# Splits two tiles ahead at the end of a projection, and the RWKV state chain inside every level

### Which function is being tuned?

```python
xn = rms_norm(h, norm_mix_pre)
z = xn @ w_in                                   # RWKV part and GLA part
y_rwkv = rwkv7_mixer(z_rwkv, ...)               # token shift, then two scans
y_gla = gla_mixer(z_gla, ...)
    qkv = silu(centred_dwconv(qkv, conv_w))     # three taps over tokens
    log_a = log_sigmoid(a_lo @ a_up + a_b) / 16
    o = gla_chunked(forward) + flip(gla_chunked(flipped))
h = h + rms_norm(concat([y_rwkv, y_gla]) @ w_out)
...
mod = silu(c) @ ada_w + ada_b                   # 6 x 1024 values, for the second block
# one step of the RWKV scan
S = S * w_t + (S @ -kk_t) b_t + v_t k_t ;  y_t = S @ r_t
```

### Which lines change?

In the first projection the order of the last tiles changes, splits of the last three tiles are issued two ahead on ScalarE and, for one of them, on VectorE. GpSimd gives the key scaling to VectorE and takes one tap of the last full tile from ScalarE. The exponential before the key scaling moves one step later. Modulation pieces are shared out anew over the steps of the first projection, and the products of the last two groups run after the last tile of the second projection. In `rwkv_mix` TensorE and VectorE run the state chain between a level's masks and its second half at every level, ScalarE copies `u0` ahead of level 2's copies, and VectorE drains the scores one level later.

```diff
@@ -38,7 +38,7 @@
 TOK = BLK + HALO
 NT_G, NT_R = 13, 14
 FULL_G, FULL_R = 7, 9
-ORDER_G = [0, 1, 2, 3, 7, 4, 8, 5, 9, 6, 10, 11, 12]
+ORDER_G = [0, 1, 2, 3, 7, 4, 8, 5, 6, 9, 10, 11, 12]
 ORDER_R = [0, 1, 2, 3, 4, 9, 5, 10, 6, 11, 7, 8, 12, 13]
 DECAY = float(np.exp(-0.5))
 LEVELS = [1, 2, 4, 8, 16, 32, 64]
@@ -298,6 +298,7 @@
 
         SQUARE_AT = list(range(7)) + [1]
         CONVS = [n for n in range(NT_G) if 1 <= ORDER_G[n] < 9]
+        LAST_FULL = CONVS[-1]
         GATES = [n for n in range(NT_G) if ORDER_G[n] >= 9]
         sums_of_rest = acc[:, 0, 2, WB * HB:WB * HB + rest]
 
@@ -380,6 +381,8 @@
                 for b in blocks(n):
                     ins = act.activation(blend_of(n)[:, b], x[:, b, 0:BLK], ACT.Copy, scale=taps[:, t - 1, 0, b:b + 1])
                 ins.then_inc(before_made, 1)
+                if n == LAST_FULL:
+                    return
                 if nth:
                     act.wait_ge(blended, nth)
                 for b in blocks(n):
@@ -424,7 +427,10 @@
                 act.activation(by_token[:, at:at + src.shape[-1]], src, ACT.Sqrt, bias=eps(core, EPS_RMS), scale=1.0 / D
                                ).then_inc(rooted, 1)
             for s in range(2, NT_G + 3):
-                w.split_high(act, s + 1)
+                if s <= LAST_FULL + 1:
+                    w.split_high(act, s + 1)
+                if s > LAST_FULL:
+                    w.split_high(act, s + 2)
                 if s == 2:
                     act.wait_ge(around, 1)
                     act.wait_ge(share_made, 2)
@@ -444,7 +450,7 @@
                     act.activation(sizes[:, :, :], sizes[:, :, :], ACT.Exp, scale=-1.0).then_inc(exp_made, 1)
                     act.wait_ge(exp_made, 1)
                     act.activation(sizes[:, :, :], sizes[:, :, :], ACT.Ln, bias=1.0).then_inc(log_made, 1)
-                if s == 9:
+                if s == 10:
                     act.wait_ge(suffix, 1)
                     act.activation(to_end, to_end, ACT.Exp, scale=1 / 16).then_inc(suffix_exp, 1)
 
@@ -453,10 +459,13 @@
             pool.wait_ge(drained, 1)
             x = with_halo(0)
             pool.tensor_tensor(in_blocks(lora[:, :]), x[:, :, 0:BLK], x[:, :, 2:HB], ALU.add).then_inc(around, 1)
-            pool.wait_ge(suffix_exp, 1)
-            pool.wait_ge(shaped, 2)
-            pool.tensor_tensor(zs[:, 0:2], zs[:, 0:2], to_end, ALU.mult).then_inc(k_scaled, 1)
-            pool.wait_ge(k_scaled, 1)
+            pool.wait_ge(loaded, LOADS)
+            pool.wait_ge(drained, LAST_FULL + 1)
+            pool.wait_ge(blended, convs_before(LAST_FULL))
+            x, t = with_halo(LAST_FULL), ORDER_G[LAST_FULL]
+            for b in blocks(LAST_FULL):
+                ins = pool.tensor_scalar(after[:, b], x[:, b, 2:HB], taps[:, t - 1, 1, b:b + 1], None, ALU.mult)
+            ins.then_inc(after_made, 1)
 
         @block.vector
         def _(dve):
@@ -541,7 +550,7 @@
             dve.wait_ge(recip, 2)
             dve.wait_ge(share_made, 2)
             for s in range(1, NT_G + 2):
-                if s >= 2:
+                if 2 <= s != LAST_FULL + 2:
                     w.split_low(dve, s + 1)
                 if s - 1 < NT_G:
                     drain(s - 1)
@@ -550,6 +559,8 @@
                     mix_first()
                 if s - 2 in CONVS:
                     conv(s - 2)
+                if s == LAST_FULL + 1:
+                    w.split_low(dve, s + 2)
                 if 3 <= s < 5:
                     least_of(2 * s - 6)
                 if s < NT_G:
@@ -573,6 +584,9 @@
                     dve.tensor_scalar(zw[:, 0:2], zw[:, 0:2], 0.125, None, ALU.mult).then_inc(q_scaled, 1)
                 if 8 <= s < 12:
                     window_sum(s - 8)
+                if s == 12:
+                    dve.wait_ge(suffix_exp, 1)
+                    dve.tensor_tensor(zs[:, 0:2], zs[:, 0:2], to_end, ALU.mult).then_inc(k_scaled, 1)
 
         @block.tensor
         def _(pe):
@@ -1036,10 +1050,10 @@
 
 
 
-    BESIDE_ATTENTION, BESIDE_RWKV = [2] + [1] * 3 + [2, 2] + [1] * 7, [2, 3, 3, 3, 3, 2, 3, 2, 3, 2, 3, 3, 0, 0]
+    BESIDE_ATTENTION, BESIDE_RWKV = [2, 1, 1, 1, 2, 3, 0, 2, 2, 1, 1, 0, 0], [2, 3, 3, 3, 3, 2, 3, 2, 3, 2, 3, 3, 0, 0]
     EARLY, EARLY_SLOTS, LATE_SLOTS = sum(BESIDE_ATTENTION), 3, 5
     ENDS = np.cumsum([0] + BESIDE_ATTENTION + BESIDE_RWKV).tolist()
-    GROUPS = 6
+    GROUPS, LAST = 6, (4, 5)
 
     def __init__(self, core, ctx, dram_ada, c, mod, rows):
 
@@ -1099,7 +1113,7 @@
     def products_after(self, pe, beside):
 
         for m in self.pieces(beside):
-            if m % KD == KD - 1:
+            if m % KD == KD - 1 and m // KD not in self.LAST:
                 self.product(pe, m // KD)
 
     def take(self, dve):
@@ -1306,7 +1320,8 @@
                     modulation.products_after(pe, NT_G + s - 1)
                 if 6 <= s < 6 + HEAD_PAIRS:
                     key_norms(s - 6)
-            modulation.products_after(pe, NT_G + NT_R - 1)
+            for g in modulation.LAST:
+                modulation.product(pe, g)
 
 
 def rwkv_prepare(core, decay_in, lora, zk, cum, kk, b, dram, norms, lora_w, lora_a):
@@ -1710,13 +1725,15 @@
                         nv_out(t)
                         if f is not None:
                             v_out(f)
+                    if s is not None and n == 2:
+                        u_out(s, 0)
                     if has_levels and n < 5:
                         for d in two:
                             act.wait_ge(*pe_level.by(f"xx{n}_{d}", t))
                             act.copy(joined(t, n, d), products_of(4 * CH, d).rearrange("p k (b s) -> p k b s", s=2 ** n)
                                      ).then_inc(*act_level(f"x{n}_{d}"))
-                    if s is not None and n in (2, 5):
-                        u_out(s, (n - 2) // 3)
+                    if s is not None and n == 5:
+                        u_out(s, 1)
                     if n == 3 and later is not None:
                         exps(later)
                 if f is not None:
@@ -2033,12 +2050,10 @@
                             front_nv(t)
                             if f is not None:
                                 front_v(f)
-                    if s is not None and n >= 4:
+                    if s is not None:
                         state_part(s, n)
                     if has_levels:
                         level_xx(t, n)
-                    if s is not None and n < 4:
-                        state_part(s, n)
                     if f is not None:
                         if n in (1, 2):
                             front_beta(f, n - 1)
@@ -2177,16 +2192,14 @@
                 for n in levels:
                     if has_levels:
                         masks_of(t, n)
+                    if f is not None and n > 1:
+                        front_out(f, ("beta0", "beta1", "kappa0", "kappa1")[n - 2])
                     if f is not None and n == 5:
                         front_x(f)
-                    if s is not None and n >= 4:
+                    if s is not None:
                         state_part(s, n)
                     if has_levels:
                         inverse_of(t, n)
-                    if s is not None and n < 4:
-                        state_part(s, n)
-                    if f is not None and n < 5:
-                        front_out(f, ("beta0", "beta1", "kappa0", "kappa1")[n - 1])
                 if s is None:
                     return
                 state_out(s, 1)
```

### What does the profiler show before the change?

How to read it: one execution, slowest core, us unless ns; L and a number is a source line. 1 busy time by engine, 2 the same in 40 slices (tenths; PEclk the granted TensorE clock), 3 DMA queues, 4 the chain that set the end, 5 groups by cost and what they waited for, 6 DMA issues and landing times. The chain is left out here.

```text
span 975.1 us, 25570 instructions; the slowest of 8 cores (960.5 to 975.1 us)
## 1 busy us (share of the span) xinstructions
PE 850.0 (87%) x11084; PEld 797.8 (82%) x11084; DVE 559.9 (57%) x1080; ACT 348.0 (36%) x794; POOL 178.8 (18%) x203
## 2 busy tenths in 40 slices
PE   4898875789999974598999997499999879999997
PEld 4797874689999952588888896499999879989996
DVE  4866874926987669366657764622220146743376
ACT  6467654622323146333333322140000240331165
POOL 0000010002214234655546620010000010000000
PEclk9999988769999888588979999699999999999999
DMA  9645401064667100100000000998887868978992
GB/s 254 183 131 151 128 24 67 10 177 121 198 183 225 59 24 1 39 4 4 4 4 5 4 5 3 310 358 287 291 263 269 309 182 237 347 253 295 258 263 68
DMA packets 112691, 146.26 MB, mean 150 GB/s; under 512 B 4738, under 2 KB 87426, under 8 KB 112580
## 3 DMA queue, kind: packets, MB, share of 16 engines
q1 hardware_dynamic: 112580, 144.63, 48.3%
HBM read 144.08 MB, written 0.52 MB: 148 GB/s over the span
## 5 line engine op out<-in xcount | busy, mean ns | idle before, releaser
L2527 PE MATMUL be_ps<-be_x,be_raw 128*128 128x130 f32 (+2 forms) x1792 | 205.0, 276 | 4.3 <-ACT be_x L2649 3.9
L2527 PEld LDWEIGHTS be_ps<-be_x,be_raw 128*128 128x128 f32 x1792 | 203.5, 192 | 5.5 <-issue 3.3
L245 PE MATMUL gp_acc<-xn_hi,wg_high 128*128 128x390 f32 (+1 forms) x216 | 54.9, 340 | 25.0 <-DVE wg_low L232 10.7
L1223 POOL TENSOR_TENSOR mixer<-rp_edge 128x256 f32<-128x256 f32 (+1 forms) x22 | 32.2, 1480 | 178.7 <-DVE rp_edge L258 178.7
L245 PEld LDWEIGHTS gp_acc<-xn_hi,wg_high 128*128 128x128 f32 x216 | 39.4, 204 | 29.5 <-DVE wg_low L232 10.7
L245 PE MATMUL rp_acc<-xn_hi,wr_high 128*128 128x390 f32 (+1 forms) x256 | 61.0, 330 | 0.0
L2689 ACT ACTIVATE be_gate<-be_gate_in 128x130 f32<-128x130 f32 (+1 forms) x44 | 15.7, 357 | 123.5 <-DVE be_gate_in L2846 123.4
L245 PE MATMUL rp_acc<-xn_lo,wr_high 128*128 128x390 f32 (+1 forms) x256 | 59.5, 325 | 0.0
L245 PE MATMUL rp_acc<-xn_hi,wr_low 128*128 128x390 f32 (+1 forms) x256 | 59.1, 323 | 0.0
L1839 PE MATMUL rw_ps<-rw_mx,rw_xt 64*64 64x32 f32 x1280 | 46.6, 222 | 6.4 <-DVE rw_mx L2130 5.3
L245 PE MATMUL gp_acc<-xn_lo,wg_high 128*128 128x390 f32 (+1 forms) x216 | 52.2, 327 | 0.0
(11 more groups left out here) (358 smaller groups left out, 1774.7 us busy)
## 6 DMA issues: line engine op xcount, KB each, us to landing
be_raw<-in_ffn_gate SPq DMA_DIRECT2D x44, 512.0 KB, 5.7
be_raw<-in_ffn_up SPq DMA_DIRECT2D x44, 512.0 KB, 6.1
be_raw<-in_ffn_down SPq DMA_DIRECT2D x38, 512.0 KB, 7.1
ada<-in_ada SPq DMA_DIRECT2D x32, 512.0 KB, 5.5
be_raw<-in_conv_in SPq DMA_DIRECT2D x24, 512.0 KB, 5.3
rows<-in_ada SPq DMA_DIRECT2D x16, 512.0 KB, 7.1
wr_raw<-in_w_rwkv SPq DMA_DIRECT2D x14, 512.0 KB, 5.8
wg_raw<-in_w_gla SPq DMA_DIRECT2D x13, 512.0 KB, 8.4
```

Of the source, the lines that this page charges most:

```text
L245: mm = pe.matmul(acc[:, s % 2, b, 0:(last - first) * HB], part[:, s % 2, k], x[:, k, first * HB:last * HB], start=(k == 0 and part is self ...
L1223: ins = pool.tensor_tensor(out_of(s, first, last), x[:, first:last, 0:BLK], x[:, first:last, 2:HB], ALU.add)
L2527: mm = pe.matmul(bank(n, columns), raw[:, piece % R, at * P:(at + 1) * P], x_of(k), start=(k == 0), stop=(k == len(tiles) - 1))
```

### What were the times without the change?

| | before |
|---|---|
| median of 3 runs | 977.01 us (976.02 to 977.12) |
| profiled execution, its own time | 976.9 us |
| its span on the slowest core | 975.1 us |
| cores, shortest and longest span | 960.5 and 975.1 us |
| mean granted clock of the cores | 0.914 to 0.934 |
| TensorE busy | 850.0 us (87%) |
| VectorE, ScalarE, GpSimd busy | 559.9, 348.0, 178.8 us |

### What did the forecast say?

TensorE sets the pace where the change acts, and the cost is in its holes. Gains of about 4 us (first projection), 2 us (second) and 4 us (RWKV levels) take 10 us off 977.0: 967 us, 8 times in 10 between 962 and 973.

### Did it help?

The edit saved 1.3% of the run time.

The changed kernel took 964.09 us in the median of 4 runs (962.34 to 967.65), the kernel before 977.07 us (976.02 to 978.94). The ratio is 0.987 with a 95% interval of 0.9845 to 0.9895: 13.0 us less. The profiled execution after took 964.6 us on its slowest core, whose span was 962.8 us.

A forecast was written before the change was run, and what follows sets the result against it.

The forecast's parts named there:

- the three terms of 4, 2 and 4 us: Gains forecast for the first projection's end (about 4 us), second projection (2 us) and RWKV levels (4 us).
- the hole ahead of the last full tile closes, a contended split ends, and 4 us of 7.8 us of holes go: First projection's end: 2.88 us hole goes, GpSimd's multiply leaves, 3 to 4 us of holes stay, about 4 us gained.
- The queue of VectorE: First projection's four short tiles: VectorE's drains, convolution tiles, splits and modulation pieces outlast their matmuls, keeping 3 to 4 us of holes.
- two modulation products behind the last tile are worth 2 us: Second projection: each product takes TensorE 1.84 us between tiles; moving two behind the last tile counts 2 us.
- The earlier product: Second projection: of the two modulation products moved behind the last tile, this one is a full gain; each takes 1.84 us.
- The later one: Second projection: the other moved modulation product falls in a tail that ScalarE, GpSimd and VectorE set.
- the level order closes most waits for masked products, 4 us: RWKV levels: of 5.3 us waits for masked products and 3.2 us for the last level's, 4 us goes.
- The reason given, that a state product covers the hole: RWKV levels 1 to 3: a state product between a level's halves covers nearly all the 5.3 us of waits.
- one core's sum stands for the kernel: Whole kernel: the summed TensorE gains, 10 us, come straight off its 977.0 us, giving 967 us.
- The way to the other side: GpSimd's multiplies slow VectorE, short tiles stretch 5 us, state chain delays ten turns 0.5 us each: about 984 us; slower 0.06.

The follow-up runs named there:

- run 17: Not a follow-up run: in "most cores run 17 to 21 us at half clock", "run" is a verb and 17 the start of a range of times.

### Why was the prediction right, and where its steps were not?

The kernel became 13.0 us faster, 977.1 to 964.1 us, against 10 us forecast. The main cause is the two projections and the stage behind the first: of the 12.3 us by which the slowest core's span shrank (975.1 to 962.8 us), 5.1 us came from the second projection, 3.2 us from the first, 2.2 us from the stage behind that, and only 1.2 us from the RWKV turns. In these three stages TensorE's idle time fell from 27.4 to 20.6 us and its time at half clock from 39.4 to 27.4 us. Over the whole span the half clock of the slowest core did not fall (155 and 154 us), because its RWKV preparation and turns had 74.4 us of it after, against 59.4 us before; its idle time fell by 13.1 us, its busy time is unchanged (850.0 and 850.8 us). On the median core the turns gave 11.4 of 20.5 us, but the kernel's time doesn't see that core. That the total lies so near the forecast is in part luck: the three terms of 4, 2 and 4 us came out on the slowest core as 3.2, 5.1 and 1.2 us, and 2.2 us came from a stage that had no term.

*Step: the hole ahead of the last full tile closes, a contended split ends, and 4 us of 7.8 us of holes go.* Mis-sized. The hole of 2.88 us closed and the slow split (4.16 us beside GpSimd's multiply, now 1.27 us) was cured. But four short tiles in a row opened holes of 3.09 and 3.95 us, and the holes sum to 7.0 us. The queue of VectorE was named as the reason in the forecast; one item was missed. The eight taps that moved to GpSimd took 7.54 us, where ScalarE had needed 2.43 us for the eight taps of a full tile, and VectorE waited 2.89 us for them. With VectorE idle a tap took 0.6 us; while VectorE ran its split, a modulation piece or its own tap, one took 1.4 to 1.6 us. At 0.6 us each the eight would have taken 4.8 us, so by this estimate 2.7 of the 2.89 us are the delay that VectorE's own work had put on GpSimd. The stage still gained 3.0 us, mainly at its other end: with the last full tile earlier, its convolution ends before the tiles do, and TensorE's wait behind the last tile fell from 3.66 to 1.22 us.

*What followed and wasn't forecast.* The next stage, 15.0 us before, is 12.8 us. Already before the change it took 12.8 us on the two cores that had waited only 1.2 us ahead of it, and 14.1 to 15.3 us, with half clock at its start, on the others. With both projections changed and the turns as before, all eight cores took 12.8 to 12.9 us.

*Step: two modulation products behind the last tile are worth 2 us.* The mechanism holds, with a term missing: the stage gained 5.8 us on the median core. The earlier product was a full gain, as forecast: where no stretch at half clock came between, the part of the stage that holds it took 14.6 us with it and 12.8 us without, so 1.8 us. The later one gained nothing, since the end of the stage is set by GpSimd, ScalarE and VectorE: from the 609th of its 768 products to the next stage every core took 30.0 us, before and after. The other 4 us is half clock. In the trace of before a stretch of it, 6.8 us on six cores and 3.4 us on one, followed a modulation product and a key norm product that stand together, which are narrow, one or two columns wide. With the new order in the turns but the old second projection, four cores had the stretch and took 17.7 us for that part, four had not and took 14.6 us: 3.1 us. With the one product put back beside the norms the stretch returned on four of eight cores; with it two tiles later on none. A second such pair, earlier in the stage, was left where it was; the half clock behind it was 6.8 us long on six cores before and on one after, otherwise 3.4 us, which is 1.6 us more gained, against 0.6 us more at the stage's start. So the forecast had the products right and missed what narrow products side by side do to the wide ones behind them. The Trainium skill, page "TensorE: Matmul & The Clock Gate", section "What's actually happening", says that the clock is set by how busy the array has been of late and takes only two rates. The traces of before and after agree, with only 0.50 and 1.00 in them. Four later traces do not: they show a third level, 0.81, two of them on all eight cores between about 88 and 250 us, and the measurement decides. And "busy" in the profile's sense did not tell the two levels apart: TensorE counted 20.00 of 20 us busy on cores with and without the stretch.

*Step: the level order closes most waits for masked products, 4 us.* At equal clock it is worth 5.2 us (at 20 us of half clock in the turns; 4.0 us at 40 us), near the forecast. The 5.3 us of waits closed, those for the last level fell from 3.2 to 1.0 us, and unnamed waits grew from 5.7 to 9.8 us, which the forecast had not. The reason given, that a state product covers the hole, was half of it: with TensorE's order alone the turns took 210.8 us and kept 2.4 us of the waits for masks and 3.2 us of the last level's, with VectorE's and ScalarE's alone 203.8 us with 3.1 and 1.3 us, with both 196.9 us. At equal clock neither alone gained anything: 203.0 and 202.7 us against 201.7 us before, with both 196.5 us. VectorE had run a score drain ahead of the next masks, and must drain the state product early enough for the next level; with TensorE's order alone the wait for the state chain's `u` grew from 0.4 to 1.4 us.

*Step: one core's sum stands for the kernel.* This is why 20.5 us on the median core became 13.0 us. Before, the half-clock time in the turns was 24 to 59 us per core and the slowest core stood 4.9 us above the median. After, most cores run 17 to 21 us at half clock, but two ran 42 and 52 us, and the slowest core stands 13.1 us above the median. In the other three executions of the changed kernel it stood 9.4 to 16.6 us above, and twice it was another core, so such a core belongs to the result. The Trainium skill, the same page, section "A second HAM failure mode: psum-queue depth-cycling", tells of a kernel with frequent short idle times whose clock went back and forth. The turns of before fit it on three cores, which reached a mean clock of 0.76 to 0.84 at 400 to 420 us, busy 17.1 to 18.4 of 20 us, and fell back to 0.50 from 420 to 440 us. The stretch on the slowest core after is another thing, as TensorE was 19.55 of 20 us busy in it.

*The way to the other side*, that GpSimd's new taps slow VectorE's operations, didn't come: VectorE's tap took 1.27 us and its split 1.28 us beside them, as elsewhere. It came the other way round, VectorE slowed GpSimd's taps, and VectorE then lost the time by waiting for them.

### What carries over to other kernels?

Look at the granted clock of every core by stage before summing holes, because a run of narrow products or a wait of 3 to 4 us can cost nearly as much again in the products behind it: here 3.6 us of narrow products were followed by a loss of 3.1 us, and a wait of 3.66 us by one of 2.2 us. Keep narrow products apart, between wide ones. Before taking work off an engine at a stage's end, see which engine ends the stage. When work is woven between a product and its mask, change the order on both engines at once, and judge by the slowest core, since a gain that most cores have can be missing on the one that counts.

### What did the runs show of the hardware that was not expected?

- A TensorE that is 100% busy can fall to half clock: 20.00 of 20 us busy at a mean clock of 0.83, fallen while two groups of narrow products ran, one and two columns wide, or right behind them; the same work on other cores stayed at 1.00. It cost 3.1 us for 6.8 us at half clock and 1.5 us for 3.4 us.
- Eight GpSimd multiplies of 128x128 by a per-partition scalar took 7.54 us, against 2.43 us for eight on ScalarE. With VectorE idle one took 0.6 us, beside VectorE's operations with two tensor inputs 1.4 to 1.6 us. They left VectorE's splits at 1.28 us, while a GpSimd multiply of two 128x1536 tensors stretched one to 4.16 us.
- All eight cores of two traces ran at a granted clock of 0.81 between about 88 and 250 us wherever they were not at half clock, and 18 cores of four traces did so for 150 us or more of the back end.
- In the first RWKV turns after the change one core stayed at half clock from 400 to 420 us while busy 19.55 of 20 us, when another, busy 19.06 of 20 us, was at 0.83 on the mean. What decides between them stays open.
